# The transposes of an expert's gated rows, one by one between the triples of the next gate product

## What was changed

In the rolled loop `gate` gets the block whose rows are to be turned. The second half of the gate product has four triples; one transpose stands behind each of them, the fourth behind the last triple. The first one waits for the gated rows and for the free bank. The signals stay: `used` on the last matmul of each unit, `mhT_ps` on the fourth transpose. The transposes of blocks 0 and 6 stay in a row.

```diff
--- before.py
+++ after.py
@@ -1394,33 +1394,42 @@
 
                 half = KD // 2
 
-                def half_depth(n, bank, a, extra):
+                def half_depth(n, bank, a, extra, between=None):
 
                     ready(n, ju + extra)
                     w = split(n, half)
                     for k in range(half):
                         ins = triple(ps[:, bank, :], lambda x_: u_[x_][:, half * a + k, 0:P], lambda x_: w(x_)[:, k, :],
                                      a == 0 and k == 0, a == 1 and k == half - 1)
+                        if between is not None and k < half - 1:
+                            between(k)
                     ins.then_inc(used, 1)
 
-                def gate(n, k, extra=0, gathered=False):
+                def gate(n, k, extra=0, gathered=False, turned=None):
                     pe.wait_ge(msilu, j * FB + (k + 1))
                     for a in range(2):
                         if gathered:
                             pe.wait_ge(g_lo, j * 2 + (a + 1))
-                        half_depth(n + a, 0, a, extra)
+                        half_depth(n + a, 0, a, extra, None if a == 0 or turned is None else lambda c: turn(turned, c))
+                    if turned is not None:
+                        turn(turned, 3).then_inc(mhT_ps, 1)
 
                 def up(n, k, extra=0):
                     pe.wait_ge(mhid, j * FB + (k + 1))
                     for a in range(2):
                         half_depth(n + a, 1, a, extra)
 
+                def turn(k, c):
+
+                    if c == 0:
+                        pe.wait_ge(mhid, j * FB + (k + 2))
+                        pe.wait_ge(mhT_lo, j * FB + (k + 1))
+                    return T.transpose(ps[:, 2, c * P:(c + 1) * P], hid[:, 0, c * P:(c + 1) * P], ident[:, :])
+
                 def hidden_T(k):
 
-                    pe.wait_ge(mhid, j * FB + (k + 2))
-                    pe.wait_ge(mhT_lo, j * FB + (k + 1))
                     for c in range(4):
-                        ins = T.transpose(ps[:, 2, c * P:(c + 1) * P], hid[:, 0, c * P:(c + 1) * P], ident[:, :])
+                        ins = turn(k, c)
                     ins.then_inc(mhT_ps, 1)
 
                 def down_block(n, k, first=False, final=False, extra=0):
@@ -1447,8 +1456,7 @@
                 down_block(first + 8, 0, first=True)
                 with pe.Fori(2, FB) as i:
                     x6 = (i - 2) * 6
-                    gate(first + 10, i, x6)
-                    hidden_T(i - 1)
+                    gate(first + 10, i, x6, turned=i - 1)
                     up(first + 12, i, x6)
                     down_block(first + 14, i - 1, extra=x6)
                 hidden_T(FB - 1)
```

## The computation

```python
def swiglu(x, w_gate, w_up, w_down):
    return (jax.nn.silu(x @ w_gate) * (x @ w_up)) @ w_down

def moe_swiglu(x, w_router, w_gate, w_up, w_down):
    t = x.reshape(B * S, D)
    logits = (t @ w_router).astype(jnp.float32)
    top_val, top_idx = lax.top_k(logits, TOP_K)
    top_w = jax.nn.softmax(top_val, axis=-1)
    gates = jnp.sum(jax.nn.one_hot(top_idx, N_EXPERTS, dtype=jnp.float32) * top_w[..., None], axis=1)
    out = jnp.zeros((B * S, D), jnp.float32)
    for e in range(N_EXPERTS):
        out = out + gates[:, e:e + 1] * swiglu(t, w_gate[e], w_up[e], w_down[e]).astype(jnp.float32)
    return out.astype(x.dtype).reshape(B, S, D)
```

## Baseline

| | before |
|---|---|
| median time | 1477.18 us |
| span of the profiled execution | 1474.2 us |
| TensorE matmul busy | 1435.4 us, 97% |
| TensorE weight load busy | 1240.8 us, 84% |
| VectorE busy | 1182.2 us, 80% |
| ScalarE busy | 962.4 us, 65% |
| HBM traffic | 427.46 MB, 290 GB/s |
| chain that ended last | TensorE 91%, of it the triples' line 85% |

### Profiler output for the unedited kernel

One profiled execution on the slowest core, in us unless ns is written; L12 is line 12 of the kernel. 1 busy time (PEld: TensorE's weight loads), 2 busy tenths in 40 slices (PEclk: granted clock), 3 DMA queues, 4 the chain that ended last, 5 costly groups with the idle time before them and its releaser, 6 DMA issues.

```text
span 1474.2 us, 21248 instructions
## 1 busy us (share of the span) xinstructions
PE 1435.4 (97%) x7799; PEld 1240.8 (84%) x7799; DVE 1182.2 (80%) x991; ACT 962.4 (65%) x839; POOL 25.8 (2%) x39
## 2 busy tenths in 40 slices
PE   6999999999998999999999999999999999999996
PEld 6997999989987888888888888888888888888885
DVE  5786444448677988988988898898888889888887
ACT  6474433345645776777677777777777777777776
POOL 2020000000000000000000000000000000000000
PEclk9999999999999999999999999999999999999998
DMA  9632556555224999899899999989989989998993
GB/s 287 224 122 94 192 186 199 191 165 172 86 108 177 332 376 376 313 378 376 313 360 385 336 349 373 373 323 364 383 321 376 377 327 350 373 374 321 375 374 129
DMA packets 207875, 427.97 MB, mean 290 GB/s; under 512 B 9976, under 2 KB 57184, under 8 KB 207840
## 3 DMA queue, kind: packets, MB, share of 16 engines
q1 hardware_dynamic: 207360, 426.42, 80.6%
q0 software_dynamic: 480, 1.06, 0.3%
HBM read 426.41 MB, written 1.05 MB: 290 GB/s over the span
## 4 chain that ended last, share of the span: by engine, by line
PE 91%; DVE 3%; ACT 3%; issue 1%; DMA 1%; SPq 0%; DVEq 0%; ACTq 0%
PE ps L1124 85%; PE ps L1377 2%; PE ps L1423 2%; ACT w_hi L465 1%; DVE w_lo L725 1%; ACT xn L487 1%; DMA raw<-in_w_in 1%; PE ps L1384 1%; PE ps L1385 1%; DVE num_s L912 0%; DVE xn L732 0%; PE ps L1245 0%; PE ps L1283 0%; PE ps L1255 0%; PE ps L1235 0%
## 5 line engine op out<-in xcount | busy, mean ns | idle before, releaser
L725 DVE TENSOR_TENSOR w_lo<-raw,w_hi 128x2048 fp32r<-128x2048 f32 x401 | 916.1, 2290 | 146.1 <-ACT w_hi L465 144.8
L465 ACT CAST w_hi<-raw 128x2048 fp32r<-128x2048 f32 x401 | 766.7, 1915 | 215.7 <-PE ps L1124 209.6
L1124 PE MATMUL ps<-w_hi,u_hi 128*128 128x512 f32 (+1 forms) x1056 | 403.6, 382 | 1.9 <-DVE u_lo L1031 1.9
L1124 PE MATMUL ps<-w_lo,u_hi 128*128 128x512 f32 (+1 forms) x1056 | 398.0, 377 | 0.0
L1124 PE MATMUL ps<-w_hi,u_lo 128*128 128x512 f32 (+1 forms) x1056 | 397.3, 376 | 0.0
L1124 PE MATMUL ps<-w_hi 128*128 128x512 f32 x1072 | 331.9, 391 | 0.0
L1124 PEld LDWEIGHTS ps<-w_hi 128*128 128x128 f32 x1072 | 199.4, 188 | 40.2
L1124 PEld LDWEIGHTS ps<-w_hi,u_hi 128*128 128x128 f32 x1056 | 198.9, 188 | 38.8 <-DVE w_lo L725 2.2
L1124 PEld LDWEIGHTS ps<-w_lo,u_hi 128*128 128x128 f32 x1056 | 198.7, 188 | 37.1
L1124 PEld LDWEIGHTS ps<-w_hi,u_lo 128*128 128x128 f32 x1056 | 199.0, 188 | 34.4
L1124 PE MATMUL ps<-w_lo,w_hi 128*128 128x512 f32 x536 | 208.7, 389 | 0.0
(11 more groups left out here) (256 smaller groups left out, 814.7 us busy)
## 6 DMA issues: line engine op xcount, KB each, us to landing
raw<-in_moe_w_gate SPq DMA_DIRECT2D x113, 1024.0 KB, 7.0
raw<-in_moe_w_up SPq DMA_DIRECT2D x112, 1024.0 KB, 7.0
raw<-in_moe_w_down SPq DMA_DIRECT2D x111, 1024.0 KB, 6.4
raw<-in_w_in SPq DMA_DIRECT2D x24, 1024.0 KB, 8.5
raw<-in_ffn_w_gate SPq DMA_DIRECT2D x11, 1024.0 KB, 5.5
raw<-in_ffn_w_up SPq DMA_DIRECT2D x11, 1024.0 KB, 5.6
raw<-in_ffn_w_down SPq DMA_DIRECT2D x11, 1024.0 KB, 5.0
raw<-in_w_out SPq DMA_DIRECT2D x8, 1024.0 KB, 4.9
```

The costliest lines, as they stand in the source:

```text
L465: a.copy(w_hi[pair(n)][:, :], raw[raw_of(n)][:, :]).then_inc(hi_done, 1)
L725: v.tensor_tensor(w_lo[pair(n)][:, :], raw[raw_of(n)][:, :], w_hi[pair(n)][:, :].bitcast(F32), ALU.subtract).then_inc(lo_done, 1)
L1124: ins = T.matmul(out_ap, lhsT, rhs, start=first and n == 0, stop=final and n == PASSES - 1)
```

## Forecast, written ahead of the run

The prediction took TensorE to bound the expert loop, with about 160 transposes costing 0.11 us each alone or in a row. The terms summed to 0, so it forecast 1477.3 us, range 1475.3 to 1480.5 us.

## On the chip

Run time stayed within half a per cent, up by 0.15%.

| | before | after |
|---|---|---|
| median time, 21 runs each | 1477.09 us | 1479.55 us |
| ratio, 95% interval | | 1.0015 (1.0008 to 1.0021) |
| span of the profiled execution | 1474.2 us | 1477.5 us |
| TensorE matmul busy | 1435.4 us, 97% | 1438.4 us, 97% |

The kernel is 2.46 us slower: clear of noise, and under 0.2% of the time. The two profiled executions differ by more, 3.3 us, but part of that is not the change's: the gather behind the second expert (line L1377 in the chain of waits) starts at 708.50 us before and at 710.20 us after. Of these 1.70 us two experts explain some 0.5 us; the rest arose ahead of them, where both kernels are the same. From that gather to the one two experts on it takes 955.28 - 708.50 = 246.78 us before and 957.50 - 710.20 = 247.30 us after, 0.26 us more per expert. Eight experts make 2.1 us.

The account below looks back on a forecast made before the run.

Parts of the forecast that it names:

- TensorE alone bounds the expert stage: Expert loop: TensorE sets the time, never idle from 700 to 1400 us; the chain of waits runs through it alone.
- a lone transpose takes the same 0.11 us as one in a row: Expert loop, between two triples: a single transpose costs 0.11 us, its own load hidden behind the matmul ahead.
- the weights of the matmul behind it fit behind one transpose: Behind the last transpose: loads begin at 1140.09 and 1140.20, so the next matmul's weights fit behind one transpose of 0.11 us.
- the cost on TensorE sums to zero: About 40 groups in the expert loop: 40 x (4 x 0.11 - 4 x 0.11) = 0.
- no fixed charge for entering or leaving a group: Transpose groups on the chain: four take 0.44 us, two 0.22 us, so 0.11 us each and nothing for the group.
- the later signal for the gate's second unit: Gate's second unit: end signalled 0.33 us later, at no cost; ScalarE first copies the transposed rows, after the fourth transpose.
- the earlier wait for the rows: Transposes' inputs: wanted some 2.4 us sooner, at no cost; their product lies a down block and half gate product back.
- The strongest way to the slower side: 160 lone transposes: about 0.04 us each adds 6.4 us, giving 1483.6 us; chance of slower by over 0.2% 0.14.
- the change of kind: Between matmul and transpose in the expert loop: one possible source of the 0.04 us charge each time, 6.4 us for 160.
- uncovered weight load: At a lone transpose: a load it can't cover, the other possible source of the 0.04 us charge, 6.4 us for 160.
- the case held likeliest: Whole kernel: time within 0.2% of before, no measurable change, chance 0.76.

## Looking back

### Why the time came out 2.5 us above before, and which step failed

The main cause of the slower time, measured: a shorter piece among TensorE's even 512-column matmuls (226.7 ns each) is followed by up to ten slower ones, at mostly 228 to 239 ns (called its tail below), and with each transpose alone between three matmuls this happens four times per turn of the expert loop (one block of 512 hidden columns) instead of once. A turn takes 16836.5 ns instead of 16786.6 ns; 40 turns make 2.0 us of the 2.46 us (ratio 1.0015, interval 1.0008 to 1.0021). The rest is within what the interval leaves open.

- That TensorE alone bounds the expert stage, so that only its own time counts, was right. After the change its matmuls still show no idle time between 700 and 1400 us, and the granted clock is 1.00 in each stretch from 500 to 1400 us, which is the 2.4 GHz level, so no drop of the clock enters.
- That a lone transpose takes the same 0.11 us as one in a row was right: 107 to 110 ns both ways, and the loads around it start at the same distances. That the weights of the matmul behind it fit behind one transpose was read from those starts alone. The records give such a load 0.19 us; whether it is done in time the trace does not show.
- That the cost on TensorE sums to zero was wrong. The step that failed is "no fixed charge for entering or leaving a group". It was read from chain pieces of 0.44 us for four transposes and 0.22 us for two, and from 72 matmuls in 16.35 us. Those pieces do not charge the group for what it does to the matmuls behind it: the group's tail, some 30 ns before the change as well, was spread unseen over the 72 (at the even pace they would be 16.32 us). In its place the runs showed a charge paid by the neighbours, 50 ns a turn with three matmuls between the transposes, 34 ns with one and 80 ns with six.
- That the later signal for the gate's second unit and the earlier wait for the rows cost nothing was right. With the four transposes in a row but behind the first triple of the half, the waits as early as with the change, the kernel took 1477.36 us against 1477.40 us.
- The strongest way to the slower side was named as a charge of 0.04 us for each lone transpose, for the change of kind or an uncovered weight load, 6.4 us in all. The side was right, the size was not: the excess is 50 / 4 = 12.5 ns for each lone transpose. The change of kind is not the cause: with four plain matmuls of 256 columns in place of the transposes the kernel took 1478.74 us with the four in a row and 1480.28 us with each alone, and with four of 512 columns, each alone, every matmul of the turn kept 226 or 227 ns. An uncovered weight load is not excluded. It did not show where it was looked for, at the transpose itself, but with 512 columns the piece is also long enough to cover the next load.
- The time forecast, 1477.3 us, was 2.25 us low; the measured 1479.55 us lies in the range given, 1475.3 to 1480.5 us, and in the case held likeliest, within 0.2% of before. It is all the same a small real loss where none was forecast.

What inside TensorE makes the tail was not found. It isn't the bank, the kind, the waits or the mere fact of other weights. Whether it is the piece's shortness as such, or that the next weight load starts while so short a piece runs, stays open. Against a load's full recorded length speaks that 256-column matmuls ahead of the experts run at an even 120 ns, each with weights of its own, though the records give their loads 0.19 us. The tail's length changes from break to break: with six matmuls between two transposes, these six together lost 38, 19 and 38 ns.

### What to carry to other kernels

Keep short pieces of TensorE work together. Where the engine is full and runs even matmuls, four transposes in a row disturb the pace once; scattered, they disturb it each time and gain nothing, because a transpose took 0.11 us in the row already. To price such a move, look at the distances between the starts of weight loads for some ten matmuls behind the piece, to the nanosecond, and not only at the piece itself in the chain of waits. Where a single matmul lies between two short pieces, take the distances between the ends of the matmuls as well: there the loads read 133 and 217 ns for a transpose and the matmul behind it, the ends 109 and 243 ns. And multiply by the number of turns before you believe in a gain or a loss.

### What the runs showed of the hardware that was not expected

- A back-to-back 512-column matmul with its own weights, in this kernel's rounded float32, holds the engine 226.7 ns and a 256-column one 120 ns (2058 of the 2312 in the kernel before, all ahead of the experts; the granted clock from 120 to 300 us, where many of them run, is 1.00). The difference, 106.7 ns for 256 columns, is one column per cycle at 2.4 GHz, so either length has 13.3 ns on top. The Trainium skill, "TensorE: Matmul & The Clock Gate", section "Back-to-back issue gap", gives about 2.5 ns over the columns for the isolated gap, 216 ns at 512 columns, and 131 ns as the sustained spacing; this case's traces, at 226.7 ns, agree with neither, and here the measurement decides.
- A 128 x 128 transpose of float32 holds it 107 to 110 ns, in a row, or alone with three or six matmuls between two. With one matmul between, the ends of the matmuls say 108 to 111 ns, the starts of the loads 132 to 135 ns.
- Matmuls ahead of a break keep their pace to within 2 or 3 ns; those behind a transpose in the expert loop take up to 239 ns and return to 226.7 ns after at most ten. Ten is not a limit: in the kernel before, behind a wait of TensorE near 423 us, ahead of the experts, more than 20 such matmuls in a row stayed at 230 to 235 ns. In every kernel the pattern repeats: 32 turns of the same kernel agree to 0.5 ns in the kernel before, and after the change four lengths of turn repeat from expert to expert.
